# The last transpose of a score visit written as a product with the identity

## The diff under test

The transposes of `kd` into banks 6 and 7 now come first, then that of the first half of `bd`; the second half of `bd` is multiplied as a float32 product with the identity (`bd` as the stationary operand) in place of a transpose, and it raises the semaphore. `mm` and `tr` are `nc.tensor.matmul` and `nc.tensor.transpose`; all operands are float32.

```diff
                         for b in range(2):
                             tr(ps[:, 6 + b, 0:P], kd[:, b * P:(b + 1) * P], ident[:])
-                            op = tr(ps[:, 6 + b, P:2 * P], bd[:, b * P:(b + 1) * P], ident[:])
-                        op.then_inc(s["tr_vk"], 1)
+                        tr(ps[:, 6, P:2 * P], bd[:, 0:P], ident[:])
+                        mm(ps[:, 7, P:2 * P], bd[:, P:T], ident[:], start=True, stop=True).then_inc(s["tr_vk"], 1)
```

## The computation

```python
def rwkv7_branch(pa, mu, w0, w2, a0, a2, k_k, k_a, r_k, ln_w, ln_b):
    ...
    kh = kk / jnp.maximum(jnp.sqrt(jnp.sum(kk * kk, axis=-1, keepdims=True)), 1e-12)
    bvec = kh * a

    def step(s, inp):
        r_t, w_t, k_t, v_t, kh_t, b_t = inp
        sa = jnp.einsum('bhvk,bhk->bhv', s, kh_t)
        s = s * w_t[:, :, None, :] - sa[..., None] * b_t[:, :, None, :] + v_t[..., None] * k_t[:, :, None, :]
        return s, jnp.einsum('bhvk,bhk->bhv', s, r_t)
```

## Where the time went without the edit

| | |
|---|---|
| median of three runs | 1115.96 us (1115.7 to 1116.47) |
| the profiled execution's own time | 1117.01 us |
| its span | 1115.3 us, granted TensorE clock 0.996 |
| TensorE matmul busy (PE) | 1100.5 us, 99% |
| TensorE weight load busy (PEld, overlaps PE) | 918.8 us, 82% |
| VectorE (DVE) busy | 807.8 us, 72% |
| ScalarE (ACT) busy | 610.7 us, 55% |
| ScalarE waits for the visit's last transpose | 20.2 us, 8 times |

### One profiled run, no edit

How to read it: one execution, slowest core, us unless ns; L and a number is a source line. 1 busy time by engine, 2 the same in 40 slices (tenths; PEclk the granted TensorE clock), 3 DMA queues, 4 the chain that set the end, 5 groups by cost and what they waited for, 6 DMA issues and landing times.

```text
span 1115.3 us, 22920 instructions
## 1 busy us (share of the span) xinstructions
PE 1100.5 (99%) x8006; PEld 918.8 (82%) x8006; DVE 807.8 (72%) x1257; ACT 610.7 (55%) x934; POOL 42.5 (4%) x68
## 2 busy tenths in 40 slices
PE   7999999999999999999999999999999999999997
PEld 5888888888888888888888888888888888888885
DVE  6888889798897988889888858445555555556564
ACT  6666575665756657576475645445344544435443
POOL 2000000000000000000000120000000000000000
PEclk8999999999999999999999999999999999999999
DMA  7766656556475655656556565666666576667663
GB/s 200 206 162 181 171 141 171 157 160 167 129 189 148 180 152 141 183 144 176 143 164 176 153 189 156 222 207 189 191 191 196 158 226 200 195 179 270 212 192 109
DMA packets 254556, 197.24 MB, mean 177 GB/s; under 512 B 23111, under 2 KB 206640, under 8 KB 254128
## 3 DMA queue, kind: packets, MB, share of 16 engines
q1 hardware_dynamic: 251748, 195.81, 60.6%
q10 hardware_dynamic: 2764, 0.85, 0.3%
HBM read 193.71 MB, written 2.11 MB: 176 GB/s over the span
## 4 chain that ended last, share of the span: by engine, by line
PE 98%; DVE 1%; ACT 1%; ACTq 0%; issue 0%
PE ps L1372 31%; PE ps L1375 15%; PE ps L1473 12%; PE ps L1475 12%; PE ps L1474 12%; PE ps L1761 3%; PE ps L1762 3%; PE ps L1760 3%; PE ps L1507 1%; PE ps L1685 1%; PE ps L1546 0%; PE ps L1402 0%; PE ps L1645 0%; PE ps L1709 0%; PE ps L1554 0%; PE ps L1582 0%
## 5 line engine op out<-in xcount | busy, mean ns | idle before, releaser
L853 DVE TENSOR_TENSOR wlo<-raw,whi 128x1024 fp32r<-128x1024 f32 x352 | 434.3, 1247 | 218.4 <-ACT whi L455 216.6
L1372 PE MATMUL ps<-hx,whi 128*128 128x512 f32 x1424 | 516.2, 405 | 1.4 <-DVE hx L884 1.3
L455 ACT ACTIVATE whi<-raw 128x1024 fp32r<-128x1024 f32 (+1 forms) x356 | 370.3, 1051 | 252.8 <-PE ps L1475 182.4
L1375 PE MATMUL ps<-hx,wlo 128*128 128x256 f32 x1424 | 399.6, 281 | 0.0
L1372 PEld LDWEIGHTS ps<-hx,whi 128*128 128x128 f32 x1424 | 268.0, 188 | 69.1 <-issue 6.9
L1375 PEld LDWEIGHTS ps<-hx,wlo 128*128 128x128 f32 x1424 | 269.8, 189 | 1.1 <-DVE lots L893 0.5
L1473 PE MATMUL ps<-whi,hx 128*128 128x512 f32 x384 | 150.4, 392 | 0.0
L1475 PE MATMUL ps<-whi,hx 128*128 128x512 f32 x384 | 149.6, 390 | 0.0
L1474 PE MATMUL ps<-wlo,hx 128*128 128x512 f32 x384 | 149.5, 389 | 0.0
L1475 PEld LDWEIGHTS ps<-whi,hx 128*128 128x128 f32 x384 | 72.1, 188 | 15.0
L1473 PEld LDWEIGHTS ps<-whi,hx 128*128 128x128 f32 x384 | 72.1, 188 | 14.9 <-issue 0.2
(11 more groups left out here) (285 smaller groups left out, 1048.4 us busy)
## 6 DMA issues: line engine op xcount, KB each, us to landing
raw<-in_w_in SPq DMA_DIRECT2D x548, 256.0 KB, 3.2
raw<-in_w_branch SPq DMA_DIRECT2D x96, 256.0 KB, 3.7
raw<-in_w_out SPq DMA_DIRECT2D x64, 256.0 KB, 3.7
o<-in_x SPq DMA_DIRECT2D x4, 512.0 KB, 5.6
o<-in_x SPq DMA_DIRECT2D x2, 1024.0 KB, 8.7
acb<-acs_rows SPq DMA_DIRECT2D x7, 256.0 KB, 3.4
out_y<-lots SPq DMA_DIRECT2D x5, 256.0 KB, 2.5
lots<-in_final_norm_w SPq DMA_DIRECT2D x1, 1024.0 KB, 11.5
```

Of the source, the lines that this page charges most:

```text
L455: sc.activation(whi[:, slot, :, 0:width], raw[:, slot, :, 0:width], ACT.Copy).then_inc(hi_done, 1)
L853: tt(wlo[:, slot, :, :], raw[:, slot, :, :], whi[:, slot, :, :].bitcast(F32), ALU.subtract).then_inc(lo_done, 1)
L1372: mm(ps[:, bank, :], whi[:, slot, k, wcol], hx[:, kt].rearrange("p a t -> p (a t)"), start=first, stop=False, skip_group_check=True)
L1375: return mm(ps[:, bank, 0:T], wlo[:, slot, k, wcol], hhi[:, kt, :], start=False, stop=last, skip_group_check=True)
```

## Measured

The kernel needs nearly the same time, 0.15% more.

| | before | after |
|---|---|---|
| median of 22 runs | 1115.95 us (1115.08 to 1117.21) | 1117.59 us (1116.86 to 1118.4) |
| ratio, 95% interval | | 1.0015 (1.0009 to 1.0021) |
| the profiled execution's own time | 1117.01 us | 1117.54 us |
| its span | 1115.3 us | 1115.8 us |
| granted TensorE clock | 0.996 | 0.995 |

The kernel is 1.64 us slower, 0.15%, with an interval from 1.0 to 2.3 us. The two profiled executions differ by only 0.53 us: the one of before lies 1.06 us above its own median and the one of after at its median. Medians, not these two spans, measure the change.

What follows compares the result with a forecast made beforehand. TensorE was taken to bound the kernel; 0.22 less 0.11 us per score visit, 0.9 us for eight, added to 1115.96 us gave 1116.8 us, with 1115.9 to 1117.7 us expected in 8 cases of 10.

Steps and rivals of the forecast that it cites:

- The bound: Whole kernel: TensorE sets the end, busy 99% of the span; what its stream gains in the score visit is paid in full.
- The price of the visit: Score visit: product of two 0.11 us instructions replaces a 0.11 us transpose, adding 0.11 us per visit, 0.9 us for eight.
- within 0.2%: Whole kernel: time after the change stays within 0.2% of the time before, chance 0.88.
- The sign: Whole kernel: slower, by 0.08%; no term is negative, as nothing of the four transposes waits.
- the switches cost nothing: TensorE, between transposes, products and the stream product behind: no gap, and the stream product takes its usual 0.23 us.
- The rival that the prediction named: Score visit: array drains on both sides of the product, twice 0.15 us per visit, 1119.2 us; slower by over 0.2%: 0.09.

## Afterwards

### Why the prediction was right, and which term was too small

**The bound held.** The prediction said that TensorE sets the end and that whatever is added to its stream in the score visit is paid in full (the score visit is the batch of instructions that holds the four transposes). TensorE is still busy for 99% of the span, and what could be located of the loss lies in TensorE's own stream. ScalarE's copy, which waits for the visit, waits 21.2 us in place of 20.2, and no wait of TensorE followed from that: its matmuls wait five times in either trace, 6.8 us in all before and 6.4 after.

**The price of the visit held.** The prediction took a full-precision product of 128 columns as two instructions of 0.11 us each and a transpose as one of 0.11, and added 0.11 us for each of eight visits, 0.9 us. The product holds 0.22 us in the chain where the transpose held 0.11, and the eight visits together grew by 0.92 us. This is the main cause of the measured 1.64 us: 56% of it, shown by the visit's rows (2.08 us before, 2.20 after). With the order of the four instructions changed and no product, the kernel took 1115.73 us beside 1115.56 of before, so the order is no part of it that can be measured. The Trainium skill, "FP8 and Floating Point Precision", section "TensorE Precision Notes", counts four passes through the array for a true float32 product. Four times 128 columns are 512, and a stream product of 512 columns holds 0.23 us in the chain, so the estimate from it is about 0.23 us; the 0.22 us of the product agrees.

**The forecast itself held, but closely.** It was 1116.8 us, "within 0.2%" the likeliest, and the range ended at 1117.7; the median came to 1117.59. The sign was right, and the loss nearly twice the 0.85 us that the forecast added. That it still lies in the range is in part luck: 0.11 us more would have been outside.

**The term that was too small: "the switches cost nothing".** The prediction read the first stream product behind a visit, saw its usual 0.23 us, and set the cost to the stream behind the visit to zero. That first product does take its usual time. What the row doesn't tell is that the stream behind the score visit has two paces, 347 and 353 ns on average for a pair (one product of 512 columns and one of 256), that it falls into one of them at the visit and keeps it for the 14 half-chunks, 56 pairs, up to the next visit: 19.42 or 19.78 us, 0.36 us apart. Both values stood in the trace of before, and the stretches behind its first and third visit would have shown them.

**Two products set the slower pace, and the visit's length doesn't.** With both halves of `bd` as products the stretch took 19.78 us behind all eight visits, and the kernel 1120.16 us, 4.6 us more than before, of which the products' own instructions are 1.84. With two transposes added instead, the visit was equally long, 2.31 us, the stretch took 19.42 us behind all eight, and the kernel took 1117.64 us beside 1115.38. With one product the pace goes either way: three of eight stretches were long (19.78 us) with the product last and three of eight with it ahead of a transpose. By that count alone one product can't be told from the kernel before, which had long stretches 5 times of 16 in its two traces. The times tell more: with one product ahead of the last transpose the kernel took 1116.89 us, and with a fifth transpose in place of a product, the visit equally long, 1116.0 us, in runs taken together. So a product cost about 0.9 us (0.4 to 1.2) beyond the visit's length, and the traces of these two kernels have three long stretches and none.

The rival that the prediction named, a gap of 0.15 us on either side of the product in each visit and 1119.2 us in all, is not what happened: the product holds 0.22 us, the transpose ahead of it 0.11 and the stream product behind it 0.23, with no gap between.

**What stays open.** The remaining 0.7 us of the change (0.1 to 1.3 by the interval) would be two long stretches, 2 times 0.36, by which a median execution after would have to exceed one of before. That is not shown. The traced execution of after lies at its median and has three. Two executions of before were traced, one 1.06 us and the other 0.9 us above the medians beside them, with three and two; that a median execution of before has about one or none is an inference from these and from the kernel with the order alone changed, which takes the same time and had none. Why products push the stream into the slower pace, and why the kernel before falls into it at times without any, wasn't found: the same instructions follow, no wait is shown in the stretch, and it isn't the clock, which is granted at 1.00 (2.4 GHz) in long and in short stretches alike.

### What to carry to other kernels

On a saturated engine an instruction that takes another's place costs the difference of the times they hold the engine, read from the chain and not from the instruction's own duration: here 0.22 for 0.11 us, although the durations of a product's instruction and of a transpose read alike, 275 and 272 ns. Here a float32 tile of 128x128 is better transposed as a transpose than by a float32 product with the identity. Where a batch of other work stands in a long stream, compare the whole stretch up to the next batch over several passes: a stream can have more than one pace, and a difference of 2% in it, 6 ns, doesn't show in the row of one product and outweighs the instruction itself in the sum (2.9 of 4.6 us with two products).

### What the runs showed that was not expected

Behind the score visit the pace of the stream takes two values and none between: over the eight traces all 64 stretches of 56 pairs took 19.41 to 19.42 or 19.78 us. Long ones were 5 of 40 behind visits of transposes alone (all five in the two traces of before), 6 of 16 behind visits with one product, and 8 of 8 behind two. The pace also differs in a part that no kernel changed: 24 pairs well ahead of the first score visit run at 353 ns in the traces of the two kernels with one and with two transposes added, and at 347 ns in the other six.

The Trainium skill, "TensorE: Matmul & The Clock Gate", section "Back-to-back issue gap", gives for a single matmul by itself 518 cycles of 2.4 GHz at 512 columns and 262 at 256; an estimate from it is 325 ns for a pair. For a stream of weight loads and products it says that both set the spacing, and gives about 131 ns at 512 columns. The traces agree with neither: a pair takes 347 or 353 ns, with the same operands and shapes, and its product of 512 columns alone holds 0.23 us. The traces decide.
